# Moving a block's last down group behind the next block's output projection

## The diff under test

The last down group of a block (g = 15) leaves its place before the next block's output projection and runs after it, tile by tile between the next block's hid tiles; the last block keeps the old order. All mix tiles of the next block now follow the tiles of down group 14. For this the residual rows ya get a second copy by the block's parity, with their loads moved earlier, and the mix rows get four buffers (MG) in place of two. The order of refills of the ur/uh/ul set follows the new order. The rule for which group uses which set (on_u) and the order of the dr/dh/dl set stay as they were, and the plan counts its 3 us for the chain of the normalisation only in the first block.

```diff
@@ -1045,6 +1045,7 @@
 OG = D // FG
 UGENS, DGENS = OG // 2 + NFG, OG // 2 + NFG
 BANKS = 4
+MG = 4
 UT = 4
 NK = SEQ // P
 Job = namedtuple("Job", "block heads keys sample")
@@ -1086,23 +1087,28 @@
                 yield "out", b, g, j
                 if g == OG - 1 and j >= 3:
                     yield "hid", b, 0, j - 3
-        ready = max(2, nt - 2)
-        for j in range(max(nt - 3, 0), ready):
-            yield "hid", b, 0, j
+        rest = list(range(max(nt - 3, 0), nt))
+        if b:
+            for j in range(MTS[b - 1]):
+                yield "down", b - 1, NFG - 1, j
+                if rest:
+                    yield "hid", b, 0, rest.pop(0)
+        while rest and rest[0] < max(2, nt - 2):
+            yield "hid", b, 0, rest.pop(0)
         yield "up", b, 0, 0
-        for j in range(ready, nt):
+        for j in rest:
             yield "hid", b, 0, j
         for part in range(1, len(up_banks(b, 0))):
             yield "up", b, 0, part
-        for g in range(NFG):
+        for g in range(NFG if b == MB - 1 else NFG - 1):
             if g + 1 < NFG:
                 yield "up", b, g + 1, 0
             for j in range(nt):
                 yield "down", b, g, j
-                if b + 1 < MB and g == NFG - 2 and j < 2:
-                    yield "mix", b + 1, 0, j
-                if b + 1 < MB and g == NFG - 1 and j + 2 < MTS[b + 1]:
-                    yield "mix", b + 1, 0, j + 2
+                if b + 1 < MB and g == NFG - 2:
+                    per = -(-MTS[b + 1] // nt)
+                    for i in range(j * per, min((j + 1) * per, MTS[b + 1])):
+                        yield "mix", b + 1, 0, i
 
 
 def on_u(kind, g):
@@ -1112,7 +1118,12 @@
 
 def up_gen(kind, b, g):
 
-    return b * UGENS + (g // 2 if kind == "out" else OG // 2 + g - 1 if kind == "up" else UGENS - 1)
+    first = b * UGENS - (b > 0)
+    if kind == "out":
+        return first + g // 2
+    if kind == "up":
+        return first + OG // 2 + (b > 0) + g - 1
+    return MB * UGENS - 1 if b == MB - 1 else (b + 1) * UGENS - 1 + OG // 2
 
 
 def down_gen(kind, b, g):
@@ -1163,7 +1174,7 @@
                 if j == MTS[b] - 1:
                     (self.u_end if on_u(kind, g) else self.d_end).append(len(self.end))
             elif kind == "up" and g == 0:
-                if j == 0:
+                if j == 0 and b == 0:
                     at += CHAIN
                 f, i = up_banks(b, g)[j]
                 at = bank((kind, b, g, f, i), 3 * KC * (up_cuts(b, g)[i][1] / 2.4 + T_MM))
@@ -1250,10 +1261,10 @@
         ssum = m.sb("ssum", [P, 1])
         wt = m.sb("wt", [P, 3, 512])
         ms = m.sb("ms", [P, MT, 512])
-        mg = m.sb("mg", [P, 2, 512])
+        mg = m.sb("mg", [P, MG, 512])
         xh = m.sb("xh", [P, KC, W], F32R)
         xl = m.sb("xl", [P, KC, W], F32R)
-        ya = m.sb("ya", [P, MT, D])
+        ya = m.sb("ya", [P, 2, MT, D])
         hn = m.sb("hn", [P, 3, D])
         ss = m.sb("ss", [P, 3, 3])
         ur = m.sb("ur", [P, KC, FG])
@@ -1275,7 +1286,7 @@
         s_kq, s_v = m.sems("kq", 2), m.sems("v", 2)
         names = ("full", "fd", "hi", "ur", "uh", "ul", "dr", "dh", "dl", "rl", "th", "sr", "sq", "msq", "rs", "hn")
         (s_full, s_fd, s_hi, s_ur, s_uh, s_ul, s_dr, s_dh, s_dl, s_rl, s_th, s_sr, s_sq, s_msq, s_rs, s_hn) = [m.sem(n) for n in names]
-        s_mg, s_x, s_yo = m.sems("mg", 2), m.sems("x", MT), m.sems("yo", MT)
+        s_mg, s_x, s_yo = m.sems("mg", MG), m.sems("x", MT), m.sems("yo", MT)
         block = m.block()
 
         rows_before = [sum(MTS[:b]) for b in range(MB + 1)]
@@ -1331,17 +1342,21 @@
                         sp.dma_start(v[:, p, 0:job.keys], new_v[0:job.keys * P, cols].rearrange("(t p) c -> p t c", p=P)).then_inc(s_v[p], 16)
 
             def up_loads():
-                for b in range(MB):
-                    for k in range(UGENS):
-                        i = b * UGENS + k
+                i = 0
+                for b in range(MB + 1):
+                    groups = [] if b == MB else [("out", g) for g in range(1, OG, 2)]
+                    groups += [("down", NFG - 1)] if b else []
+                    groups += [] if b == MB else [("up", g) for g in range(1, NFG)]
+                    for kind, g in groups:
                         yield -80e3 if i == 0 else gen_start(plan.u_end, i - 1)
                         if i:
                             sp.wait_ge(s_ul, 2 * i)
-                        if k == UGENS - 1:
-                            sp.dma_start(ur2, w_down[(NFG - 1) * FG:, :].rearrange("(c p) n -> p c n", p=P)).then_inc(s_ur, 16)
+                        if kind == "down":
+                            sp.dma_start(ur2, w_down[g * FG:, :].rearrange("(c p) n -> p c n", p=P)).then_inc(s_ur, 16)
                         else:
-                            src = w_out[:, (2 * k + 1) * FG:(2 * k + 2) * FG] if k < OG // 2 else w_up[:, (k + 1 - OG // 2) * FG:(k + 2 - OG // 2) * FG]
+                            src = (w_out if kind == "out" else w_up)[:, g * FG:(g + 1) * FG]
                             sp.dma_start(ur[:], src.rearrange("(c p) n -> p c n", p=P)).then_inc(s_ur, 16)
+                        i += 1
 
             def down_loads():
                 for b in range(MB):
@@ -1361,11 +1376,12 @@
                 for b in range(MB):
                     for j in range(MTS[b]):
                         t = rows_before[b] + j
-                        p = t % 2
-                        if t < 2:
+                        p = t % MG
+                        if t < MG:
                             yield -70e3
                         else:
-                            pb, pj = (b, j - 2) if j >= 2 else (b - 1, MTS[b - 1] + j - 2)
+                            pb = max(i for i in range(MB) if rows_before[i] <= t - MG)
+                            pj = t - MG - rows_before[pb]
                             yield plan.done("mix", pb, pj, 0)
                             sp.wait_ge(s_full, plan.full("mix", pb, pj, 0))
                         sp.dma_start(mg[:, p], rows(mix, t)).then_inc(s_mg[p], 16)
@@ -1375,12 +1391,11 @@
                     for j in range(MTS[b]):
                         if b == 0:
                             yield -70e3
-                        elif any(n > j for n in MTS[:b]):
-                            yield min(plan.done("down", b - 1, NFG - 1, min(j, MTS[b - 1] - 1), 1) + 5000.0, plan.begun("out", b, 0, j))
-                            sp.wait_ge(s_yo[j], 16 * sum(n > j for n in MTS[:b]))
                         else:
-                            yield plan.begun("out", b, 0, 0)
-                        sp.dma_start(ya[:, j], rows(x, rows_before[b] + j)).then_inc(s_x[j], 16)
+                            yield plan.begun("up", b - 1, 3, 0, 0)
+                            if any(n > j for n in MTS[:b - 1]):
+                                sp.wait_ge(s_yo[j], 16 * sum(n > j for n in MTS[:b - 1]))
+                        sp.dma_start(ya[:, b % 2, j], rows(x, rows_before[b] + j)).then_inc(s_x[j], 16)
 
             def row_stores():
                 for b in range(MB):
@@ -1389,7 +1404,7 @@
                         sp.wait_ge(s_fd, plan.full("down", b, NFG - 1, j, 1))
                         t = rows_before[b] + j
                         n = DEC if t == TILES - 1 else P
-                        sp.dma_start(y[t * P:t * P + n, :], ya[0:n, j]).then_inc(s_yo[j], 16)
+                        sp.dma_start(y[t * P:t * P + n, :], ya[0:n, b % 2, j]).then_inc(s_yo[j], 16)
 
             def next_kq(u):
                 if u(-1) is not None and u(-1) in job_first:
@@ -1470,10 +1485,10 @@
                     yield plan.start[k]
                     free(k)
                     if a2 == 0:
-                        pe.wait_ge(s_mg[t % 2], 16 * (t // 2 + 1))
+                        pe.wait_ge(s_mg[t % MG], 16 * (t // MG + 1))
                     elif j == 0:
                         pe.wait_ge(s_of, outs_done(b))
-                    src = mg[:, t % 2] if a2 == 0 else ms[:, j]
+                    src = mg[:, t % MG] if a2 == 0 else ms[:, j]
                     for c in range(4):
                         mm = pe.transpose(dp[:, k % BANKS, c * P:(c + 1) * P], src[:, c * P:(c + 1) * P], idt[:])
                     mm.then_inc(s_full, 1)
@@ -1683,7 +1698,7 @@
                             act.wait_ge(s_full, plan.full("hid", b, j - 3, 1))
                         elif b:
                             act.wait_ge(s_full, plan.full("hid", b - 1, MTS[b - 1] - 1, 1))
-                        act.activation(hn[:, j % 3], ya[:, j], ACT.Square, accum_out=ss[:, j % 3, 0:1]).then_inc(s_sq, 1)
+                        act.activation(hn[:, j % 3], ya[:, b % 2, j], ACT.Square, accum_out=ss[:, j % 3, 0:1]).then_inc(s_sq, 1)
 
             def hidden():
                 for b in range(MB):
@@ -1781,7 +1796,7 @@
                             dve.wait_ge(s_full, k + 1)
                             if gg == 0:
```

(6 more changed lines are left out.)

## The computation

```python
def finish(x, o_gla, gate, o_sb, gla_norm_g, w_out, norm2_g, w_up, w_down):
    B, T = x.shape[0], x.shape[1]
    og = rmsnorm(o_gla, gla_norm_g).transpose(0, 2, 1, 3).reshape(B, T, GLA_WIDTH) * jax.nn.silu(gate)
    mix = jnp.concatenate([og, o_sb.reshape(B, T, SB_WIDTH)], axis=-1).astype(x.dtype)
    h = x + mix @ w_out
    u = rmsnorm(h, norm2_g).astype(x.dtype) @ w_up
    return h + jnp.square(jax.nn.relu(u)) @ w_down
```

## The kernel as it stood

| what | value |
|---|---|
| median time of three runs | 3234.47 us |
| time of the profiled execution | 3235.57 us |
| its span in the profile | 3233.5 us |
| TensorE busy | 3104.9 us (96%) |
| VectorE busy | 1905.3 us (59%) |
| ScalarE busy | 1732.7 us (54%) |
| GpSimd busy | 1102.1 us (34%) |
| mean granted TensorE clock | 0.979 of full speed |

### Profiler output for the unedited kernel

How to read it: one execution, slowest core, us unless ns; L and a number is a source line. 1 busy time by engine, 2 the same in 40 slices (tenths; PEclk the granted TensorE clock), 3 DMA queues, 4 the chain that set the end, 5 groups by cost and what they waited for, 6 DMA issues and landing times. The chain is left out here.

```text
span 3233.5 us, 49170 instructions
## 1 busy us (share of the span) xinstructions
PE 3104.9 (96%) x18410; PEld 2669.8 (83%) x18410; DVE 1905.3 (59%) x3388; ACT 1732.7 (54%) x3224; POOL 1102.1 (34%) x642
## 2 busy tenths in 40 slices
PE   6999999999769998999999999999999999999999
PEld 5778787877669998888888988888898888888998
DVE  2565656556446665666666777776756676653333
ACT  3544534444357764655555666666646555543443
POOL 0231414214135662333223322222332332334665
PEclk9999999999869999999999999999999999999999
DMA  4554544444364554232333422222252333334443
GB/s 149 176 165 146 181 131 146 154 130 126 116 183 139 175 166 154 72 101 85 111 94 119 126 80 87 87 89 89 88 179 84 107 98 110 96 98 140 130 134 117
DMA packets 309565, 400.69 MB, mean 124 GB/s; under 512 B 69249, under 2 KB 223890, under 8 KB 308306
## 3 DMA queue, kind: packets, MB, share of 16 engines
q1 hardware_dynamic: 309330, 397.55, 39.2%
HBM read 339.95 MB, written 57.54 MB: 123 GB/s over the span
## 5 line engine op out<-in xcount | busy, mean ns | idle before, releaser
L1847 POOL TENSOR_TENSOR st_ul<-st_ur,st_uh 128x1024 fp32r<-128x1024 f32 x180 | 430.5, 2413 | 766.1 <-ACT st_uh L1655 766.1
L1854 POOL TENSOR_TENSOR st_dl<-st_dr,st_dh 128x1024 fp32r<-128x1024 f32 x180 | 427.5, 2397 | 686.3 <-ACT st_dh L1665 686.3
L1821 DVE TENSOR_TENSOR st_ya<-st_ya,st_dp 128x512 f32<-128x512 f32 x544 | 368.7, 680 | 102.0 <-PE st_dp L1575 100.5
L1622 ACT ACTIVATE st_a<-st_z 128x512 f32<-128x512 f32 (+3 forms) x336 | 177.0, 527 | 395.9 <-PE st_z L1434 261.6
L1747 DVE TENSOR_TENSOR_SCAN st_g<-st_z,st_g,st_a 128x511 f32<-128x511 f32 (+3 forms) x336 | 370.9, 1104 | 16.0 <-DVE st_g L1740 0.8
L1808 DVE TENSOR_TENSOR st_tl<-st_dp,st_th 128x512 fp32r<-128x512 f32 (+2 forms) x168 | 96.8, 576 | 440.7 <-ACT st_dp L1703 440.6
L1457 PEld LDWEIGHTS st_po<-st_v,st_wt 128*128 128x128 f32 x2256 | 303.6, 195 | 41.2 <-DMA st_v<-out_new_v 19.0
L1575 PE MATMUL st_dp<-st_dh,st_tl 128*128 128x512 f32 x1020 | 336.7, 401 | 0.0
L1575 PE MATMUL st_dp<-st_dh,st_th 128*128 128x512 f32 x1020 | 336.0, 401 | 0.6 <-DVE st_ya L1821 0.6
L1575 PE MATMUL st_dp<-st_dl,st_th 128*128 128x512 f32 x1020 | 335.2, 400 | 0.0
L492 PE MATMUL fr_pj<-fr_wl,fr_xh 128*128 128x512 f32 x816 | 329.9, 404 | 0.0
(11 more groups left out here) (166 smaller groups left out, 5845.2 us busy)
## 6 DMA issues: line engine op xcount, KB each, us to landing
st_ur<-in_w_up SPq DMA_DIRECT2D x75, 1024.0 KB, 5.4
st_dr<-in_w_down SPq DMA_DIRECT2D x75, 1024.0 KB, 4.9
fr_wr<-in_w_in SPq DMA_DIRECT2D x96, 512.0 KB, 4.0
k_t<-fr_stT SPq DMA_DIRECT2D x21, 512.0 KB, 4.2
st_ur<-in_w_out SPq DMA_DIRECT2D x10, 1024.0 KB, 5.7
st_dr<-in_w_out SPq DMA_DIRECT2D x10, 1024.0 KB, 6.2
fr_xb<-in_x SPq DMA_DIRECT2D x17, 512.0 KB, 5.0
q_t<-fr_stT SPq DMA_DIRECT2D x17, 512.0 KB, 4.9
```

The source lines that it names most:

```text
L1821: dve.tensor_tensor(part, part, dp[:, k % BANKS], ALU.add).then_inc(s_fd, 1)
L1847: pool.tensor_tensor(ul[:, c], ur[:, c], raw(uh[:, c]), ALU.subtract).then_inc(s_ul, 1)
L1854: pool.tensor_tensor(dl[:, k], dr[:, k], raw(dh[:, k]), ALU.subtract).then_inc(s_dl, 1)
```

## Expected

TensorE was taken to bound the kernel where the change acts. New waits of 38 us less 18 us removed give +20 us, with the clock about +22 us, so 3257 us, range 3230 to 3285 us.

## Timing with the edit

Slower: a run takes 0.64% more time than it did.

The changed kernel takes 3255.23 us (median of four runs, 3254.05 to 3256.81) against 3234.39 us for the kernel before on the same chip. The ratio is 1.0064, with a 95% interval of 1.0052 to 1.0077. In the profiles the span grows from 3233.5 to 3254.8 us, by 21.3 us.

A forecast was written before the change was run, and what follows sets the result against it.

The forecast's parts named there:

- Slower, at 3257 us: Whole kernel: slower than the kernel before, at 3257 us; chance 0.77 of slower by over 0.2%.
- Eight bare waits of 4 to 6 us, about 38 us: At four seams, two weight splits each lie bare, so TensorE waits 4 to 6 us each, about 38 us added.
- 18 us of removed waits: At the seams into the second and last blocks, waits for mix, hidden and normalised rows go, with smaller ones 18 us.
- The clock, about even to slightly worse: TensorE's granted clock: up to 18 us back at two seams, against about 2 us for each of eight new waits.
- The other side, near 3208 us: At the seams attention pieces cover most of both splits, the clock stays full, time near 3208 us; faster: chance 0.16.

## Looking back

### Why the prediction came out as it did

**The main cause.** The changed kernel runs each block's last down group (number 15) after the next block's output projection, but each group keeps its weight set, of which there are two. So two pairs of groups that share a set became neighbours at each of four seams: down group 14 with the next block's first output group, and its last output group with the moved down group. A set's next weights are split (rounded by ScalarE, then subtracted by GpSimd) only when its last matmul has run, which takes some 6 us, so TensorE stood still eight times, 45.2 us in all. Exchanging the sets of the output groups, with everything else of the change kept, took the eight waits away and brought the time from 3255.23 to 3204.01 us; the kernel before was at 3234 to 3236 us. The same exchange in the kernel before, where it makes one such pair per seam, put in four waits (23.2 us) and cost about 24 us.

**Slower, at 3257 us.** The direction was right, and 3255.23 us lies 2 us from it, well inside 3230 to 3285 us. The terms of the sum were less exact than the sum.

**Eight bare waits of 4 to 6 us, about 38 us.** The mechanism was right and the size low: 20.2 us at the first output groups and 25.0 us at the moved groups. I had taken off a mix or hidden tile of 1.2 us (the transposes of the next rows) and a stray attention piece at each. At the moved groups that hardly helped: each wait was about 6.1 to 6.5 us. At three of the four a hidden tile of about 1.0 us did run first, but GpSimd took 5.64 us there for the two subtractions and not 4.75 us; at the last seam no tile stood between.

**18 us of removed waits.** This was low. Set against the kernel before, the exchanged kernel shows what the change is worth without its bare waits: idle time falls from 128.6 to 3202.1 - 3096.9 = 105.2 us, by 23.4 us. I had counted the waits for mix, hidden and normalised rows that I had seen, and missed three. A 6.42 us wait of an attention piece for VectorE, in the same stretch as the first two, went with the new buffers. A 3.5 us wait of an attention piece for ScalarE at the third block's seam is down to 0.4 us in the exchanged kernel. And the first up group of the fourth block waited 5.44 us, outside the stretches that I had read; in the exchanged kernel that wait is gone. The timeline of the kernel before there:

```profile
2455.18 0.76 PE L1531 MATMUL st_dp<-st_xh,st_dh 128*128 128x256 f32 x2 [5.44 <-DVE st_xl L1772]
```

The new buffers, mix places and early loads alone gave 18 us (3217.57 us). The moved group with its new tile order, its weights hidden by the exchange, and the plan without its 3 us gave 14 us more; these were not tried apart.

**The clock, about even to slightly worse.** This is the term that was sized worst. It set some 2 us for each of eight waits, 16 us, against up to 18 us that would come back, and put about 2 us into the sum. (Taken as worded, 2 us each beyond what the old waits cost, it would be 16 us net, which the sum does not hold.) The price of a wait was good: with the eight waits TensorE's busy time for the same matmuls is 15.9 us above that of the exchanged kernel (3112.8 against 3096.9 us), 2.0 us a wait. What came back was not: without the bare waits busy time falls by only 8.0 us (3104.9 to 3096.9). The 18 us took the whole shortfall of the clock at two seams for a price of waits. At the second block's it went, from 0.91 to 1.00; at the last it rose only from 0.91 to 0.93. Most of what is left there is a stretch that begins in the last block's first up group, in which TensorE waits for nothing. The kernel before had one like it. Windows (stretch, length, TensorE busy, granted clock, DMA share, GB/s), first of the exchanged kernel, then of the kernel before:

```profile
1200.00:1320.00 120.00, 117.68 (x876) 1.00 0.40 124
2880.00:2980.00 100.00, 97.55 (x641) 0.93 0.36 116
2956.00:2962.00 6.00, 6.00 (x26) 0.50 0.31 118
```

```profile
1205.00:1325.00 120.00, 101.42 (x758) 0.91 0.38 125
2986.00:2992.00 6.00, 6.00 (x31) 0.55 0.01 3
```

So the clock cost 7.9 us net and not about 2 us. Idle time rose by 13.4 us and not by 20, so the two errors cancelled, and that the forecast came within 2 us is luck.

**The other side, near 3208 us.** This was the case that attention pieces would cover most of both splits. They did not: all eight waits came. But its price was good: with the splits hidden by the exchange the time was 3204.01 us.

### What to carry to other kernels

When a piece of work is moved in an order that alternates between two buffer sets, list the sets in the new order: two neighbours on one set lay most or all of the split bare, here 3.9 to 6.5 us plus about 2 us of clock each. The cure was not to undo the move but to change which group uses which set, and the same move went from 21 us slower to 32 us faster than the kernel before. Price a reorder by its waits and its matmuls' clock apart, and check that the terms in the text are those in the sum.

### What the runs showed that I had not expected

- A wait of TensorE of 6.0 us was followed by 5.2 us at a granted clock of 0.50, and over eight waits busy time grew by 15.9 us for the same matmuls. So a third as much again as the waits themselves (45.2 us) went into the clock. But a low clock is no proof of a wait: from 2956 to 2962 us of the exchanged kernel it was 0.50 with TensorE busy throughout.
- The eight waits of 45.2 us cost only 36.8 us of idle time (142.0 less 105.2 us), since small waits come up in the exchanged kernel that the long ones had probably swallowed: 3.4 us of hid tiles and 1.6 us of output groups for VectorE's low halves, 2.1 us more of down groups for their sums, and 1.0 us more of attention, 8.1 us together.
- At three moved groups one of GpSimd's two subtractions took some 3.3 us where the median is 2.4 us, and VectorE normalised rows at that time (1.44 us for a pass that takes 1.28 us elsewhere). With the sets exchanged the split at that time is the other set's, and there too one subtraction took 3.37 us. That the two engines slowed each other was not tried apart.
- Whether the waits for rows or the attention's places set the 6.42 us wait of the attention piece stays open: it went with the new buffers, and also with the exchange of sets in the kernel before.
